# The first forgetting head is fetched while the projections still run, and its values are loaded straight beside their ones

## The chip, the cores and the metric

The kernel runs on 8 cores of one Trainium2 chip. Each core owns 256 of the 2048 tokens and computes the whole layer for them; nothing is exchanged between cores, each computes the keys and values that it needs itself. The metric is the device time in microseconds of the slowest core.

## The reference, cut to what matters

```
h = rmsnorm(x, pre_attn_g);  proj = h @ w_in
qa, ka, va, qb, kb, vb, f_logit = split(proj)
out_a = sliding-window attention with sinks (8 heads, 2 key heads)
F = cumsum(log_sigmoid(f_logit + b))                  # per head
out_b = softmax(qb.kb / 8 + F[t] - F[s], s <= t) @ vb # 8 forgetting heads, d = 64
x = x + rmsnorm(concat(out_a, out_b) @ w_out, post_attn_g)
h = rmsnorm(x, pre_ffn_g)
x = x + rmsnorm((gelu(conv_a(h @ w_a)) * conv_g(h @ w_g)) @ w_down, post_ffn_g)
```

Sizes: SEQ 2048, D 1024, HEAD_DIM 64, D_FF 2816, all float32. The change concerns `out_b`: how keys (kb), values (vb) and queries (qb) of the forgetting heads come into on-chip memory.

## The kernel before, in words

The program has four stages, each a Block of its own: at its end all engines meet, and the next one starts on all of them at once. They are `own_projections` (queries of the core's own 256 + 2 tokens, keys and values of the window), `keys_and_values`, `forgetting_attention` and `output_and_mlp`.

**keys_and_values** goes through the sequence in 8 blocks of 256 tokens. A block has 8 chunks of TensorE's work (4 for values, 4 for keys), a chunk has 4 quarters. The list `STEPS` says which small tasks TensorE, VectorE, ScalarE and GpSimd do in each quarter, 256 quarters in all (`LAST`) and 9 more steps behind them. Tasks R, T, C, S, O and D are window attention of eight heads. Task X is one rough maximum for the forgetting heads: TensorE multiplies a key tile by the head's query, VectorE (L965) folds the result with its forget sums into `fox_top`; the last block's 16 X tasks are steps LAST - 7 to LAST + 8. All these tasks share three PSUM banks in turn: TensorE may fill a bank only when VectorE has read the task three turns back. GpSimd makes `p_lo` (L748) for tasks S, the last three of them in quarters 239, 240 and 241, which tasks O of quarters 246, 247 and 248 read. It also adds up the gates (L708 to 716), the last time in quarter 246.

In the last block the order of chunks is v0 v0 v1 v1 k0 k0 k1 k1, so the value projection ends four chunks before the key projection. SP stores every value tile in `v_all` (L634) and the keys, split in a high and a low part, in `k_parts` (L629), both in HBM.

**forgetting_attention** goes through 8 heads of 16 key tiles. For a tile TensorE makes scores (L1336, L1337, and a mask L1339 for the last three), ScalarE the exponential (L1244), and seven tiles later TensorE weighs the values (L1351). `value` is 128 wide, 64 values and 64 ones, so that a weighing also gives the sum of the weights. Before a head's scores, `fox_top` must be turned into a row: TensorE transposes (L1312, L1313), VectorE reduces (L1265, L1266), TensorE transposes again (L1318, L1319), VectorE writes the row (L1271). This is done for head h + 1 while head h is scored, and for head 0 at the start of the stage.

SP issues the loads in one order: queries of head 0, first half of the values of heads 0 and 1 (L1203), second half of the keys of head 0 (L1186), the other half of the values, the other queries (L1213), keys of head 1 (L1196), values of heads 2 and 3. ScalarE issues the first half of the keys of head 0. Then for each head from 2 on: keys as soon as the head two before it has been scored, one unit of `w_out` (L1222), and after every odd head the values of two heads. Keys go to two buffers, each with three loads of 512 KB into 64 partitions. Values land in `v_raw`, 128 floats for a token (two heads), and VectorE copies each head's half beside the ones (L1259). The keys of head 0 lie where the weights of the projection lay (`R1`), so they can be loaded only when that stage has ended. VectorE does `column`, `row` and the value copies in order: column 0, row 0, values of head 0 in two halves, then column 1.

Of the kernel before, what the change touches and what calls it, by code (L numbers as in the profile page):

```python
# [22 lines left out]
P = 128  # L23
# [40 lines left out]
FIRST_PARTS = 2 * (2 * S + NT * P + NT * HD)  # L64
# [426 lines left out]
def keys_and_values(nc, c, dram, R1, win):  # L491
# [25 lines left out]
    for b in range(NB):  # L517
# [13 lines left out]
    with ExitStack() as ctx:  # L531
# [53 lines left out]
        side, side_read = m.sem("side"), m.sem("side_read")  # L585
        q_in = [m.sem(f"q_in{i}") for i in range(2)]
# [24 lines left out]
        with nc.Block() as block:  # L611
            @block.sync
            def _(sp):
# [21 lines left out]

                sp.wait_ge(lo_done, KD)
# [9 lines left out]
                for n in range(N):  # L646
# [10 lines left out]
                    if i == 0 and b:  # L657
                        store_k(b - 1, 1)
                    if n == ends(b, "k0") + 1:
                        store_k(b, 0)  # L660
                    for h in range(2, H):
# [3 lines left out]
                for i in range(2):  # L665
                    sp.wait_ge(k_out[i], 32 * NB)
                    sp.wait_ge(v_out[i], 16 * NB)

            @block.gpsimd
            def _(pool):  # L670
# [162 lines left out]
            def _(dve):  # L833
# [133 lines left out]

                DO = {"R": rough, "S": shift, "X": fox_maximum, "D": divide}
                ONCE = {"T": column, "C": row, "F": forget, "N": rms, "B": broadcast}

# [41 lines left out]

                nc.vector.tensor_scalar(c["F_ref8"][:], acc[:, REF + 1], 1.0 / SCALE, None, ALU.mult)

            @block.tensor
            def _(pe):
# [107 lines left out]

                DO = {"R": rough, "S": score, "O": output, "X": fox_rough}
                ONCE = {"T": tops, "C": row, "F": forget, "N": means, "B": broadcast}

# [18 lines left out]
def forgetting_attention(nc, c, dram, R1):  # L1146
# [6 lines left out]
    with ExitStack() as ctx:  # L1153
        m = Space(nc, ctx, "fox")
        r1 = Carve(R1)
        k_hh = r1.cut(2, S)
        k_l1 = r1.cut(2, S)
        v_raw = m.sb("v_raw", [P, 2, NT, P])
        q_hl = m.sb("q_hl", [P, H, Q], F32R)
        q_h1 = m.sb("q_h1", [HD + 1, H, Q], F32R)  # L1160
        value = m.sb("value", [P, 2, NT, P])
# [9 lines left out]
        placed, first_in, made = m.sem("placed"), m.sem("first_in"), m.sem("made")  # L1171
        first_hi_done = m.sem("first_hi_done")
        k_in = [m.sem(f"k_in{i}") for i in range(2)]
        v_in = [[m.sem(f"v_in{i}{e}") for e in range(2)] for i in range(2)]
        v_done = m.sem("v_done")
# [6 lines left out]
        def load_half(engine, half, sem):  # L1182

# [661 lines left out]
```

## Time and profile before

| what | value |
|---|---|
| runs of the kernel before | 771.82 and 796.65 us, median 784.23 |
| profiled execution | 770.73 us, its slowest core 769.1 us from first to last instruction |
| spans of cores 0 to 7 | 758.4, 763.6, 769.1, 763.9, 761.8, 765.8, 759.0, 762.7 us |
| TensorE, VectorE, ScalarE, GpSimd busy (core 2) | 642.5, 465.1, 314.2, 111.2 us |
| keys_and_values ends, forgetting_attention starts | 387.5 us |
| forgetting_attention ends, output_and_mlp starts | 513.8 us |
| DMA over the span | 101.50 MB, 132 GB/s |

The profile is of one execution, and its rows are of the slowest core (core 2). PE is TensorE's matmuls, PEld its weight loads, DVE VectorE, ACT ScalarE, POOL GpSimd, SP the engine that issues most DMAs; q behind a name is the engine's own queue. In a row of the timeline the first number is the start in us, the second the duration of what is merged into it; in brackets stands the idle time before it and what ended it. In a row of the stretches, each engine's busy us stand with its instructions, then the granted TensorE clock (1.00 is 2.4 GHz, 0.50 is 1.2 GHz), the mean busy share of the 16 DMA engines and GB/s. A transfer counts for its whole duration in the share, so it can pass 1.

### The profile page before, as it was taken

The numbers are of one execution on the slowest core, as the hardware profiler recorded it, in microseconds if no ns is written. First come the engines' busy times: TensorE is split into PE (matmuls) and PEld (weight loads), VectorE is DVE, ScalarE is ACT, GpSimd is POOL, SyncE is SP. The second block draws the span as 40 slices with busy tenths as digits, with TensorE's granted clock in tenths as the row PEclk, the third lists the DMA queues.
The fourth block names the chain that finished last, engine by engine and source line by source line (L and its number), as shares of the span: only waits on it lengthen the run. The fifth ranks groups of instructions, "written<-read, shape, count | busy, mean of one in ns | idle before, by whom it ended". The sixth has DMA issues, their size and how long they took to land. (4 is left out here: it accounts for less than half of the span.)

```text
span 769.1 us, 14987 instructions; the slowest of 8 cores (758.4 to 769.1 us)
## 1 busy us (share of the span) xinstructions
PE 642.5 (84%) x4633; PEld 610.2 (79%) x4633; DVE 465.1 (60%) x859; ACT 314.2 (41%) x559; POOL 111.2 (14%) x155
## 2 busy tenths in 40 slices
PE   4664679898899889899936999979499999999991
PEld 3664579888798889889825888869389999999991
DVE  4775455666577686856711333237568888778855
ACT  4522415040323222221022566566636655556533
POOL 2311132222222313222220000000300000000001
PEclk9988689898989999899956999989799999999996
DMA  8597334150514142311179799627225756656401
GB/s 245 184 224 177 90 97 125 46 142 35 135 41 130 36 134 65 106 42 57 49 159 227 152 216 235 143 62 250 79 89 169 213 188 188 181 184 190 138 2 55
DMA packets 50091, 101.50 MB, mean 132 GB/s; under 512 B 4864, under 2 KB 32384, under 8 KB 47648
## 3 DMA queue, kind: packets, MB, share of 16 engines
q1 hardware_dynamic: 47600, 97.65, 46.6%
q10 hardware_dynamic: 2416, 2.90, 1.7%
q8 instruction: 41, 0.67, 0.4%
q14 instruction: 34, 0.28, 0.1%
HBM read 84.06 MB, written 16.47 MB: 131 GB/s over the span
## 5 line engine op out<-in xcount | busy, mean ns | idle before, releaser
L139 PE MATMUL mlp_units<-mlp_h_hi,all_parts 128*128 128x258 f32 x344 | 98.8, 287 | 10.0 <-POOL mlp_h_lo L1462 9.9
L1027 PE MATMUL kv_v<-all_parts,kv_x_hi 128*128 128x260 f32 x512 | 88.4, 296 | 14.1 <-DVE kv_x_lo L836 13.3
L140 PE MATMUL mlp_units<-mlp_h_lo,all_parts 128*128 128x258 f32 x344 | 98.0, 285 | 0.0
L141 PE MATMUL mlp_units<-mlp_h_hi,all_parts 128*128 128x258 f32 x344 | 97.7, 284 | 0.0
L1572 DVE TENSOR_TENSOR all_parts<-all_raw,all_parts 128x1024 fp32r<-128x1024 f32 x73 | 88.4, 1218 | 5.0 <-ACT all_parts L1488 5.0
L1027 PEld LDWEIGHTS kv_v<-all_parts,kv_x_hi 128*128 128x128 f32 x512 | 74.4, 198 | 15.3 <-issue 14.7
L1244 ACT ACTIVATE fox_prob<-fox_scores,attention_negF 128x258 f32<-128x258 f32 x128 | 60.1, 478 | 48.7 <-PE fox_scores L1337 39.5
L1351 PE MATMUL fox_o<-fox_prob,fox_value 128*128 128x258 f32 x256 | 79.4, 397 | 0.0
L139 PE MATMUL kv_k<-kv_x_hi,all_parts 128*128 128x256 f32 x256 | 79.0, 308 | 0.0
L1488 ACT ACTIVATE all_parts<-all_raw 128x1024 fp32r<-128x1024 f32 x73 | 76.2, 1047 | 4.2 <-PE mlp_units L141 4.2
L965 DVE SCALAR_TENSOR_TENSOR attention_fox_top<-kv_steps,kv_negF,attention_fox_top 128x258 f32<-128x258 f32 x120 | 56.6, 480 | 33.1 <-PE kv_steps L1119 29.8
L140 PE MATMUL kv_k<-kv_x_lo,all_parts 128*128 128x256 f32 x256 | 76.6, 299 | 0.0
L141 PE MATMUL kv_k<-kv_x_hi,all_parts 128*128 128x256 f32 x256 | 76.5, 299 | 0.0
L139 PEld LDWEIGHTS mlp_units<-mlp_h_hi,all_parts 128*128 128x128 f32 x344 | 65.4, 190 | 11.0 <-issue 10.9
L1336 PE MATMUL fox_scores<-fox_q_hl,all_parts 128*128 128x258 f32 x128 | 61.9, 483 | 13.5 <-DMA all_parts<-k_parts 13.3
L141 PEld LDWEIGHTS mlp_units<-mlp_h_hi,all_parts 128*128 128x128 f32 x344 | 66.0, 192 | 0.0
L140 PEld LDWEIGHTS mlp_units<-mlp_h_lo,all_parts 128*128 128x128 f32 x344 | 65.9, 192 | 0.0
L139 PEld LDWEIGHTS kv_k<-kv_x_hi,all_parts 128*128 128x128 f32 x256 | 53.3, 208 | 0.2
L140 PEld LDWEIGHTS kv_k<-kv_x_lo,all_parts 128*128 128x128 f32 x256 | 53.3, 208 | 0.1
L141 PEld LDWEIGHTS kv_k<-kv_x_hi,all_parts 128*128 128x128 f32 x256 | 53.2, 208 | 0.0
L1027 PE MATMUL kv_v<-all_parts,kv_x_lo 128*128 128x260 f32 x256 | 52.9, 289 | 0.0
L139 PE MATMUL mlp_y<-mlp_m_hi,all_parts 128*128 128x256 f32 x176 | 49.7, 283 | 0.0
(223 smaller groups left out, 1513.3 us busy)
## 6 DMA issues: line engine op xcount, KB each, us to landing
all_raw<-w_a SPq DMA_DIRECT2D x22, 512.0 KB, 3.9
all_raw<-w_g SPq DMA_DIRECT2D x22, 512.0 KB, 3.8
all_raw<-w_down SPq DMA_DIRECT2D x22, 512.0 KB, 3.8
all_parts<-k_parts SPq DMA_DIRECT2D x21, 512.0 KB, 9.5
all_raw<-xT SPq DMA_DIRECT2D x8, 1024.0 KB, 6.3
all_raw<-w_own SPq DMA_DIRECT2D x10, 512.0 KB, 10.5
v_all<-all_raw SPq DMA_DIRECT2D x16, 260.0 KB, 2.0
k_parts<-kv_k_hi SPq DMA_DIRECT2D x16, 256.0 KB, 2.2
```

Of the source, the lines that this page charges most:

```text
L139: nc.tensor.matmul(out, w_hi, x_hi, start=start, stop=False)
L140: nc.tensor.matmul(out, w_hi, x_lo, start=False, stop=False)
L141: return nc.tensor.matmul(out, w_lo, x_hi, start=False, stop=stop)
L965: nc.vector.scalar_tensor_tensor(out, ps_s[:, turn % BANKS, 0:Q], negF8[:, t, h:h + 1], out, ALU.add, ALU.max).then_inc(side_read, 1)
L1027: i = nc.tensor.matmul(ps_v[:, e, 0:VH], x[:, b % 2, k, t * P:(t + 1) * P], w[:, k, e * VH:(e + 1) * VH], start=first, stop=last)
L1244: nc.scalar.activation(prob[:, u % RING], ps_s[:, u % BANKS, 0:Q], ACT.Exp, scale=SCALE, bias=negF[:, t, h:h + 1]).then_inc(exp_done, 1)
L1336: nc.tensor.matmul(out, k_hh[:, h % 2, keys], q_hl[:, h], start=True, stop=False)
L1351: nc.tensor.matmul(out, value[:, h % 2, t], prob[:, u % RING], start=t == 0, stop=t == NT - 1).then_inc(weighted, 1)
L1488: nc.scalar.activation(w_hi[n % PARTS], raw[:, n % RAWS], ACT.Copy).then_inc(w_hi_done, 1)
L1572: nc.vector.tensor_tensor(w_lo[n % PARTS], raw[:, n % RAWS], w_hi[n % PARTS].bitcast(F32), ALU.subtract).then_inc(w_lo_done, 1)
```

## The change

It takes the first forgetting head's preparation out of `forgetting_attention` and puts it into the last block of `keys_and_values`:

- The weights' region `R1` is cut anew. In the part of the value weights, free once the last value projection is done, lie keys, values and queries of head 0 (buffer 0) and the queries of head 1; buffer 1 and the first parts of w_out lie in the part of the key weights.
- SP, at the start of chunk k0 of the last block (`first_head_early`): 3 loads of the keys of head 0 for the first 7 blocks, 6 loads of queries of heads 0 and 1, and, after GpSimd's two new memsets (`ones_done`), one load of 14 value tiles. Behind the store of k0 (`first_head_rest`): the last block's keys and two value tiles, copied from on-chip tiles by 3 and 2 DMAs. SP waits for all of them at the end of the stage.
- New tasks FT and FC of heads 0 and 1 (column and row) at LAST - 3 and LAST (head 0), LAST - 1 and LAST + 2 (head 1). F_ref8 is computed in the first of the FC tasks.
- In `forgetting_attention` nothing is loaded for head 0. SP's order is: keys of head 1, values of head 1 (after two memsets of buffer 1), 6 loads of the queries of heads 2 to 7 (193.5 KB each), then for each head from 2 on its keys, one unit of w_out, and its values, once the head two before it has been weighed.
- Values are loaded by one DMA a head, 64 floats for a token straight into `value`, whose rows are 128 floats; `v_raw` and VectorE's copies are gone. TensorE reads `value` as float32, as before.

```
@@ keys_and_values
+    for kind, after in (("FT", (4, 6)), ("FC", (7, 9))):
+        for h in range(2):
+            STEPS[LAST - H + 1 + after[h]].append((kind, h, 0))
...
+                def first_head_early():
+                    sp.wait_ge(v_done, NT)
+                    seen = slice(0, (NB - 1) * BLK)
+                    sp.wait_ge(k_out[0], 32 * (NB - 1))
+                    for tile, part in ((fox["k_hh"][0][0:HD, seen], 0), (fox["k_hh"][0][HD:P, seen], 0), (fox["k_l1"][0][0:HD, seen], 1)):
+                        sp.dma_start(tile.bitcast(F32), dram["k_parts"][part, 0, 0:HD, seen]).then_inc(fox["keys_in"], 16)
+                    for e in range(2):
+                        half = slice(e * HD, (e + 1) * HD)
+                        for tile, kind in ((fox["q_hl"][0:HD, e], 2), (fox["q_hl"][HD:P, e], 3), (fox["q_h1"][0:HD, e], 2)):
+                            sp.dma_start(tile.bitcast(F32), dram["q_parts"][kind, half, 0]).then_inc(fox["q_in"], 16)
+                    for i in range(2):
+                        sp.wait_ge(v_out[i], 16 * (NB - 1))
+                    sp.wait_ge(ones_done, 2)
+                    sp.dma_start(fox["value"][0][:, 0:BLOCK_T0, 0:HD].bitcast(F32),
+                                 dram["v_all"].rearrange("t p n -> p t n")[:, 0:BLOCK_T0, 0:HD]).then_inc(fox["values_in"], 16)
+                def first_head_rest():
+                    last = slice((NB - 1) * BLK, NB * BLK)
+                    sp.wait_ge(k_lo_done, (NB - 1) * 2 + 1)
+                    for tile, part in ((fox["k_hh"][0][0:HD, last], k_hi[0:HD, (NB - 1) % 2, 0]), (fox["k_hh"][0][HD:P, last], k_hi[0:HD, (NB - 1) % 2, 0]),
+                                       (fox["k_l1"][0][0:HD, last], k_lo[0:HD, 0, 0])):
+                        sp.dma_start(tile.bitcast(F32), part.bitcast(F32)).then_inc(fox["keys_in"], 16)
+                    sp.wait_ge(v_copied, NT)
+                    for t in range(TB):
+                        sp.dma_start(fox["value"][0][:, BLOCK_T0 + t, 0:HD].bitcast(F32), v_st[:, t, 0:HD]).then_inc(fox["values_in"], 16)
...
+                    if s == LAST - 4 * QUARTERS:
+                        pool.wait_ge(v_done, NT)
+                        pool.wait_ge(p_lo_done, sum(kind == "S" for steps in STEPS[:s + 1] for kind, _, _ in steps))
+                        nc.gpsimd.memset(fox["k_l1"][0][HD:HD + 1].bitcast(F32), 1.0).then_inc(ones_done, 1)
+                        pool.wait_ge(ones_done, 1)
+                        nc.gpsimd.memset(fox["value"][0][:, :, HD:].bitcast(F32), 1.0).then_inc(ones_done, 1)
+                        pool.wait_ge(ones_done, 2)
...
+                def fox_column(h):
+                    turn = TURN["FT", h, 0]
+                    dve.wait_ge(side, turn + 1)
+                    dve.wait_ge(side, TURN["FC", 0, 0] + 1 if h else TURN["C", H - 1, 0] + 1)
+                    tops = ps_s[:, turn % BANKS]
+                    nc.vector.tensor_reduce(col[:], tops[:, 0:2 * P].rearrange("p (a b) -> p a b", a=2), AX_X, ALU.max)
+                    nc.vector.tensor_reduce(col_halo[0:HALO, 0:1], tops[0:HALO, 2 * P:3 * P], AX_X, ALU.max).then_inc(side_read, 1)
...
@@ forgetting_attention, SP
+                def load_values(h):
+                    if h >= 2:
+                        sp.wait_ge(weighted, (h - 1) * NT)
+                    else:
+                        sp.wait_ge(made, 2)
+                    sp.dma_start(value[h % 2][:, :, 0:HD].bitcast(F32),
+                                 dram["v_all"].rearrange("t p n -> p t n")[:, :, h * HD:(h + 1) * HD]).then_inc(v_in[h % 2], 16)
+                load_keys(1)
+                load_values(1)
                 for e in range(2):
+                    for tile, kind in ((more_hl[0:HD], 2), (more_hl[HD:P], 3), (more_h1[0:HD], 2)):
+                        sp.dma_start(tile.rearrange("p (j e) q -> p e j q", e=2)[:, e].bitcast(F32),
+                                     dram["q_parts"][kind, e * HD:(e + 1) * HD, 1:]).then_inc(placed, 16)
                 for h in range(2, H):
                     load_keys(h)
                     for n in range((h - 2) * RAWS // (H - 2), (h - 1) * RAWS // (H - 2)):
                         sp.dma_start(c["weights"][:, n], dram["w_out"][n]).then_inc(c["weights_in"][n], 16)
+                    load_values(h)
...
@@ forgetting_attention, TensorE
-                tops(0)
-                row(0)
-                pe.wait_ge(made, 3)
                 for u in range(NU + LAG):
                     if u < NU:
                         h, t = HEAD_TILES[u]
                         score(u)
-                        if h + 1 < H:
+                        if 2 <= h + 1 < H:
@@ output_and_mlp
         w_hi = [c["first_parts"][:, 0]] + [r1.cut(UNIT) for _ in range(PARTS - 1)]
+        r1.at = WK_FLOATS
         w_lo = [c["first_parts"][:, 1]] + [r1.cut(UNIT) for _ in range(PARTS - 1)]
```

## Rows read from the trace of the kernel before

**Rows 1.** The page, engines busy; spans of the cores, the second slowest.

```profile
PE 642.5 (84%) x4633; PEld 610.2 (79%) x4633; DVE 465.1 (60%) x859; ACT 314.2 (41%) x559; POOL 111.2 (14%) x155
...
core 5: 765.8 us, clock 0.909
```

**Rows 2.** List of waits, 385 to 520 us: us in total, times, longest.

```profile
DVE fox_value L1259 <- DMA fox_v_raw<-v_all: 13.8, 2, 8.7
PE fox_scores L1336 <- DMA all_parts<-k_parts: 13.3, 3, 7.3
...
PE fox_tops L1318 <- DVE fox_col_halo L1266: 5.3, 2, 4.5
```

**Rows 3.** Timeline of TensorE: first matmul behind each stop, and the last weighings.

```profile
397.24 0.55 PE L1336 MATMUL fox_scores<-fox_q_hl,all_parts 128*128 128x258 f32 x1 [7.26 <-DMA all_parts<-k_parts]
...
405.92 0.58 PE L1318 MATMUL fox_tops<-all_ident,fox_col 128*1 128x128 f32 x2 [4.46 <-DVE fox_col_halo L1266]
...
419.92 0.55 PE L1336 MATMUL fox_scores<-fox_q_hl,all_parts 128*128 128x258 f32 x1 [4.66 <-DMA all_parts<-k_parts]
...
484.56 0.36 PE L1336 MATMUL fox_scores<-fox_q_hl,all_parts 128*128 128x258 f32 x1 [1.35 <-DMA all_parts<-k_parts]
...
507.41 3.65 PE L1351 MATMUL fox_o<-fox_prob,fox_value 128*128 128x258 f32 x16
```

**Rows 4.** Stretches of core 2: PE, PEld, DVE, ACT, POOL, clock, DMA share, GB/s.

```profile
387.00:397.00 10.00, 1.55 (x6) 0.59 (x6) 1.34 (x5) 0.00 (x0) 5.35 (x3) 0.50 0.69 126
397.00:401.00 4.00, 3.76 (x17) 3.71 (x18) 0.43 (x1) 2.90 (x6) 0.00 (x0) 0.50 1.08 253
...
404.00:409.00 5.00, 3.08 (x10) 2.30 (x11) 2.19 (x6) 0.48 (x1) 0.00 (x0) 0.55 1.13 213
406.00:411.00 5.00, 5.00 (x17) 3.91 (x17) 1.24 (x3) 1.10 (x3) 0.00 (x0) 0.50 1.17 225
411.00:415.00 4.00, 4.00 (x25) 3.58 (x23) 0.00 (x0) 2.25 (x6) 0.00 (x0) 0.96 0.97 210
436.00:459.00 23.00, 22.74 (x138) 20.08 (x137) 7.42 (x14) 14.78 (x31) 0.00 (x0) 1.00 0.99 229
439.00:444.00 5.00, 5.00 (x32) 4.34 (x31) 3.45 (x6) 3.10 (x8) 0.00 (x0) 1.00 1.01 220
444.00:446.00 2.00, 2.00 (x15) 1.86 (x14) 0.00 (x0) 1.35 (x3) 0.00 (x0) 1.00 0.94 282
447.00:449.00 2.00, 2.00 (x14) 1.83 (x13) 0.61 (x2) 1.25 (x3) 0.00 (x0) 1.00 1.22 291
460.00:462.00 2.00, 2.00 (x14) 1.85 (x12) 0.51 (x2) 0.98 (x3) 0.00 (x0) 1.00 0.97 94
```

**Rows 5.** Timeline of SP: the k0 store, and the keys of heads 3 to 5.

```profile
373.56 0.37 SPq L629 DMA_DIRECT2D k_parts<-kv_k_hi  x1
...
434.24 1.73 SPq L1196 DMA_DIRECT2D all_parts<-k_parts  x3
...
446.26 1.73 SPq L1196 DMA_DIRECT2D all_parts<-k_parts  x3
...
458.29 1.73 SPq L1196 DMA_DIRECT2D all_parts<-k_parts  x3
```

**Rows 6.** Timeline of VectorE: last maxima, then column and row of head 0.

```profile
380.98 5.60 DVE L965 SCALAR_TENSOR_TENSOR attention_fox_top<-kv_steps,kv_negF,attention_fox_top 128x258 f32<-128x258 f32 x11
...
388.55 0.42 DVE L1265 TENSOR_REDUCE fox_col<-fox_tops 128x2 f32<-128x256 f32 x1 [1.29 <-PE fox_tops L1313]
388.89 0.27 DVE L1266 TENSOR_REDUCE fox_col_halo<-fox_tops 2x1 f32<-2x128 f32 x1
390.09 0.48 DVE L1271 TENSOR_SCALAR fox_q_h<-fox_tops,attention_F_ref 1x258 fp32r<-1x258 f32 x1 [0.93 <-PE fox_tops L1319]
```

**Rows 7.** Timeline of GpSimd: memsets of both heads' buffers.

```profile
387.53 3.50 POOL L1231 MEMSET all_parts<- 1x4096 f32 x1 [4.98 <-POOLq L611]
391.15 1.85 POOL L1234 MEMSET fox_value<- 128x1024 f32 x2
```

More of the change, by code:

```diff
@@ L966, in fox_maximum, with fox_row @@
                                                        ALU.add, ALU.max).then_inc(side_read, 1)
+                def fox_column(h):
[5 more added lines that the diff above has]
+                    nc.vector.tensor_reduce(col_halo[0:HALO, 0:1], tops[0:HALO, 2 * P:3 * P], AX_X, ALU.max).then_inc(side_read, 1)
+                def fox_row(h):
+                    turn = TURN["FC", h, 0]
+                    if h == 0:
+                        dve.wait_ge(F_done, (REF // TB + 1) * (TB + 3))
+                        nc.vector.tensor_scalar(c["F_ref8"][:], acc[:, REF + 1], 1.0 / SCALE, None, ALU.mult).then_inc(ref_done, 1)
+                        dve.wait_ge(ref_done, 1)
+                    dve.wait_ge(side, turn + 1)
+                    nc.vector.tensor_scalar(fox["q_h1"][HD:HD + 1, h], ps_s[0:1, turn % BANKS, 0:Q], c["F_ref8"][0:1, h:h + 1], -1.0,
+                                            ALU.add, ALU.mult).then_inc(side_read, 1)
                 DO = {"R": rough, "S": shift, "X": fox_maximum, "D": divide}
-                ONCE = {"T": column, "C": row, "F": forget, "N": rms, "B": broadcast}
+                ONCE = {"T": column, "C": row, "F": forget, "N": rms, "B": broadcast, "FT": fox_column, "FC": fox_row}
                 low(0, 0)
@@ L1154, in forgetting_attention @@
         m = Space(nc, ctx, "fox")
[L1155 to L1161, printed above, removed]
+        k_hh, k_l1, value = fox["k_hh"], fox["k_l1"], fox["value"]
+        more_hl = m.sb("q_hl", [P, H - 2, Q], F32R)
+        more_h1 = m.sb("q_h1", [HD + 1, H - 2, Q], F32R)
+        q_hl = lambda h: fox["q_hl"][:, h] if h < 2 else more_hl[:, h - 2]
+        q_h1 = lambda h: fox["q_h1"][0:HD + 1, h] if h < 2 else more_h1[:, h - 2]
         prob = m.sb("prob", [P, RING, Q])
@@ L1181, in forgetting_attention @@
         half_of = lambda h: slice(h % 2 * HD, (h % 2 + 1) * HD)
-        def load_half(engine, half, sem):
-            cols = slice(half * S // 2, (half + 1) * S // 2)
-            for tile, part in ((k_hh[0:HD, 0, cols], 0), (k_hh[HD:P, 0, cols], 0), (k_l1[0:HD, 0, cols], 1)):
-                engine.dma_start(tile.bitcast(F32), dram["k_parts"][part, 0, 0:HD, cols]).then_inc(sem, 16)
         with nc.Block() as block:
@@ L1268, in row @@
                 def row(h):
[L1270 to L1271 removed]
+                    dve.wait_ge(rowT, h - 1)
+                    nc.vector.tensor_scalar(q_h1(h)[HD:HD + 1], ps_t[0:1, 0:Q], c["F_ref8"][0:1, h:h + 1], -1.0, ALU.add, ALU.mult).then_inc(row_done, 1)
                 def invert(h, e):
@@ L1335, in score @@
                     masked = t >= NT - WT
-                    nc.tensor.matmul(out, k_hh[:, h % 2, keys], q_hl[:, h], start=True, stop=False)
-                    i = nc.tensor.matmul(out, k_l1[0:HD + 1, h % 2, keys], q_h1[:, h], start=False, stop=not masked)
+                    nc.tensor.matmul(out, k_hh[h % 2][:, keys], q_hl(h), start=True, stop=False)
+                    i = nc.tensor.matmul(out, k_l1[h % 2][0:HD + 1, keys], q_h1(h), start=False, stop=not masked)
                     if masked:
@@ L1350, in weigh @@
                     pe.wait_ge(exp_done, u + 1)
-                    nc.tensor.matmul(out, value[:, h % 2, t], prob[:, u % RING], start=t == 0, stop=t == NT - 1).then_inc(weighted, 1)
-                tops(0)
-                row(0)
-                pe.wait_ge(made, 3)
+                    nc.tensor.matmul(out, value[h % 2][:, t].bitcast(F32), prob[:, u % RING], start=t == 0, stop=t == NT - 1).then_inc(weighted, 1)
                 for u in range(NU + LAG):
```

120 lines of the change are left out of this document (53 added, 67 removed).

## The prediction, made before the changed kernel was run

> **What bounds the kernel now.** The page has TensorE busy for 642.5 us, 84% of the span [rows 1], so I looked first for the places where it stands still, and read there what ended each wait. The list of waits for 385 to 520 us, the boundary into forgetting attention and that stage itself, names them [rows 2]: the scores matmul waited three times for keys (13.3 us in all, the longest 7.3), the second transposes of head 1 waited 5.3 us for VectorE, and VectorE in turn stood 13.8 us before two value copies, waiting for a DMA. So behind all of it stand transfers. The timeline puts them in order [rows 3]: the stage's first score comes at 397.24 us after 7.26 us of idleness; the head 1 transposes at 405.92 after 4.46 (VectorE is in order, and a value copy that lacks its data stands ahead of the column of head 1); head 1's first score at 419.92 after 4.66; head 6's at 484.56 after 1.35; the last weighing ends at 507.41 + 3.65 = 511.06. Each long stop costs twice. The table of stretches shows a granted clock of 0.50 (the 1.2 GHz level) from 406 to 411 us, behind the 4.46 us stop, with 17 matmuls in 5 us, where 411 to 415 at 0.96 has 25 in 4 us [rows 4]: 17 matmuls are worth 2.7 us at that pace, so the slow piece costs 2.3. Behind the 1.35 us stop the clock is still up: its matmul takes 0.36 us, those behind the long stops 0.55 [rows 3].
>
> Where no stop falls, SP asks for the next keys whenever a head has been scored: 434.24, then 446.26 [rows 5]. **A head is 12.0 us**, TensorE's own pace. Beside it the DMA share is 0.99 at 229 GB/s over 436 to 459 us [rows 4]. DMA is thus as full as TensorE here, and every transfer has to be priced.
>
> **DMA prices**, from stretches that hold nearly one kind of transfer [rows 4]. A head's keys (3 x 512 KB = 1.57 MB) at 220 GB/s: 7.1 us. One w_out unit (0.52 MB) at 282: 1.9. Values in today's pieces of 512 B, 291 GB/s: 1.8 us for 0.52 MB. Queries (rows of 1032 B), 213: 5.6 us for the 6 x 193.5 KB = 1.19 MB that the changed stage fetches. A load into an idle queue comes late: keys asked for at 458.29 [rows 5], only 94 GB/s in 460 to 462 us [rows 4], full rate from 462: 3.7 us.
>
> **The unknown price** is the new value load. It writes 64 floats beside the ones, so 2048 pieces of 256 B for each head where there were 1024 of 512 B for the same bytes. The near end is the same time per byte, 1.8 us; the far end of the plain cases is the same time per piece as today's, 1.8 x 16 / 1024 = 28 ns on each engine, 3.6 us. The nearest row, the same read with pieces of twice the size, stands behind both; I take the middle, 2.7. A price below 1.8 would need a small piece to be cheaper per byte than a large one, which nothing suggests; above 3.6 is a rival below.
> The Trainium skill, "DMA: Bandwidth & Descriptors", section "Why small descriptors are slow (HBM only)", gives a fixed overhead of about 3 cycles beside one cycle per 32 B; an estimate from it is 11 cycles for 256 B against 19 for 512, so 2.1 us, and the sum below would end 0.6 us earlier. No row here has such pieces in bulk.
>
> **Part 1: work moved into the end of the projections.** VectorE sets that end: the last eleven maxima run back to back from 380.98, 5.60 us [rows 6]. It now also reduces two heads' columns (2 x (0.42 + 0.27)) and writes two rows (2 x 0.48) there: 2.4 us. The column of head 1 must wait for the transposes of head 0's row, which TensorE can issue only once VectorE has read the maximum before: from the end of a column to the start of the row today is 389.16 to 390.09 [rows 6], 0.9 us. Together 3.3. F_ref8 only changes place. TensorE's twelve small transposes fill its waits. Block start then moves from 387.53 to 390.8.
> GpSimd's two memsets (half of 3.50 and half of 1.85, 2.7 us [rows 7]) go ahead of the last p_lo and the last forget sums. I cost them at nothing: the last p_lo is a task of quarter 241 and is read at quarter 248, and the forget sums, due at 246, are first needed by a maximum of 249. Without that cover they cost up to 2.7. SP's early fetches (3 keys, 6 queries, 1 value, then 3 + 2 copies from on-chip tiles) stand behind the last v_all store and ahead of the two last k_parts stores; SP waits there for the memsets, but what is behind it is due only at 373.56, the k0 store [rows 5], and the last 1.3 MB or so of its loads need some 6 us at the rates above. Their price on the path: 0 to 2.7.
>
> **Part 2: the first head.** Its data is there, and its tops and row are done, so scores start at block start. Eight scores at the low clock (17 matmuls in 4 us, rows 4, of which 16): 3.7 us with the start. Then eight tiles with weighing at 12.0/16 = 0.75, and 0.5 us more until the clock is up: head 1 could begin at 10.2 us after block start. SP asks for its keys at block start: 3.7 + 7.1 = 10.8. So **head 1 starts at +10.8**, a stop of 0.6. Its values follow at 13.5, needed at 10.8 + 5.3 (seven tiles later): hidden. The 0.9 + 1.8 us of memsets ahead of that load are hidden under the keys.
>
> **Part 3: what is late next, the keys of head 2.** In SP's order stand keys 1, values 1, the six query loads and then keys 2: 10.8 + 2.7 + 5.6 + 7.1 = 26.2. TensorE would be there at 10.8 + 12.0 = 22.8. A stop of 3.4 us, nearer to 4.66 than to 1.35, so I add the slow clock, 2.3. From then on a head wants 7.1 + 1.9 + 2.7 = 11.7 us of DMA beside 12.0 of TensorE: just enough, and evener than now, where two heads' values come together and delay the keys of head 6 (the 1.35).
>
> **Part 4: the copies leave VectorE**, 16 x 0.42 us; VectorE has slack in this stage, so only their order counted (in part 2).
>
> **The sum.** 390.8 + 26.2 + 2.3 + five heads (60.1) + the last head with its weighing (511.06 - 484.56 - 12.0 = 14.5) = 493.9, against 511.06: 17.2 us less. Nothing behind changes: w_lo only lies elsewhere. The profiled execution took 770.73 us, 1.6 beside its span. 770.7 - 17.2 = 753.5; the next core stands 3.3 us ahead [rows 1], and I take core 2 to keep the end. I say **754 us**. The median shown, 784.23, is the middle of two runs 25 us apart; the profiled execution stands with the faster (771.82), and my times are of that kind.
>
> **Rivals.**
> (a) *Small pieces are slow, and DMA becomes the bound.* If a 256 B piece cost twice what a 512 B piece does, values take 7.2 us and a head wants 16.2 of DMA against 12.0. Keys 2 land at 30.7, heads 2 to 6 go at 16.2, and the last head's values come 1.9 + 7.2 = 9.1 after its keys where 5.3 is free: 390.8 + 30.7 + 81.0 + 14.5 + 3.8 = 520.8, 9.7 us later than now, **780 us**. With v for the price, the end is 470.4 + 7v; it decides from v = 5.8 us, 45 ns a piece. For it: DMA share is 0.99 already. Against it: the pieces of 512 B run at 291 GB/s, faster than keys in rows of 8 KB at 220, so the count of pieces is not what limits now. 0.12.
> The Trainium skill, same page, "Specifications", says that below 512 B the DMA does read-modify-write; by that rule (a) holds.
> (b) *The seam is longer.* The memsets' 2.7 us come onto the path, and the first transfers run at the 126 GB/s seen in 387 to 397 us [rows 4], so the first keys take 12.5 instead of 10.8: 4.4 us, **758 us**. If the early loads miss the block's end, SP's last waits hold the barrier, with the same sign. For: that stretch is slow now. Against: it held many small requests, not three large ones. 0.22.
> (c) *Less is late.* Values cost 1.8 and the stop at head 2, then 2.5 us, does not lower the clock: 3.2 us better, **750 us**; with no stop at all at head 2 it is 390.8 + 10.8 + 72.1 + 14.5 = 488.2, so 748. For: 1.35 us of idleness left the clock up. Against: 4.46 and 4.66 took it down. 0.22.
>
> **How the numbers follow.** The forecast (751 to 757) has 0.44, and the three above 0.56. Range 747 to 774: below, case (c) with no stop; above, (b) and prices of a piece between mine and (a)'s; left out is the full (a) and little else. A measurement of this kernel tells about 2% (15.4 us, so 755.3) from no change. Under it lie (c) and two thirds of the forecast: faster 0.52. Slower by 2% would need 786 us, beyond (a): 0.04. The rest, 0.44, is within 2%, with (b), the last third of the forecast and most of (a).
>
> **What would show it.** Right: first score within 0.2 us of block start, that start at 390 to 391.5; a key wait below 1 us at head 1 and of 2 to 4 us at head 2, with a piece at 0.5 clock behind it; no wait for keys later; DMA share close to 1 in steady heads. Wrong: waits of some 4 us before every head, or weighings that wait for values (a); a block start beyond 392.5 (b); clock 1.0 from head 1 on (c).

## The result: 1.7% faster, 758.38 us

The changed kernel takes **758.38 us** as the median of 11 executions (lowest 753.31), the kernel before 769.74 as the median of 10 beside it. The ratio is **0.983, interval 0.980 to 0.986**, so about 12.9 us less. The profiled execution took 754.97 us. In some executions, most of them in the later sets, the cores of one die had a lower granted clock; the ratio above leaves these out, and since they lengthen what follows the forgetting stage (271 us instead of 258 in a repeat of the changed kernel) and not the two lengths used below, the experiments are compared by those lengths.

The page of the changed kernel, profiled on core 3: engines busy, two of its groups of instructions, and the DMA packets of the whole span.

```profile
PE 640.2 (85%) x4633; PEld 609.3 (81%) x4633; DVE 460.9 (61%) x843; ACT 313.8 (42%) x559; POOL 110.7 (15%) x156
...
DMA packets 58364, 101.51 MB, mean 135 GB/s; under 512 B 21328, under 2 KB 40848, under 8 KB 55920
...
L1396 PE MATMUL fox_o<-fox_prob,all_parts 128*128 128x258 f32 x256 | 78.1, 391 | 0.0
...
L1381 PE MATMUL fox_scores<-fox_q_hl,all_parts 128*128 128x258 f32 x96 | 45.8, 478 | 6.1 <-DMA all_parts<-k_parts 6.1
```

TensorE does the same work as before [rows 1], with less idle time. Of the 13.3 us of waits for keys and 5.3 us behind VectorE [rows 2], 6.1 us for keys are left. The timeline of TensorE on core 3 shows where they fall (start, duration, what; in brackets the idle time and what ended it):

```profile
388.65 0.55 PE L1381 MATMUL fox_scores<-all_parts 128*128 128x258 f32 x1 [1.75 <-PEq L617]
...
399.86 0.44 PE L1381 MATMUL fox_scores<-all_parts 128*128 128x258 f32 x1
...
417.92 0.55 PE L1381 MATMUL fox_scores<-fox_q_hl,all_parts 128*128 128x258 f32 x1 [5.68 <-DMA all_parts<-k_parts]
...
491.65 3.65 PE L1396 MATMUL fox_o<-fox_prob,all_parts 128*128 128x258 f32 x16
```

The first score comes at the stage's start, head 1 starts 11.2 us behind it without a stop, head 2 after a stop of 5.68 us, and the last weighing ends at 495.30. The clock follows the long stop, as it did before [rows 4]. These are stretches of core 3 (us; busy us and instructions of PE, PEld, DVE, ACT, POOL; granted clock, DMA share, GB/s):

```profile
410.00:412.00 2.00, 2.00 (x14) 1.72 (x12) 0.00 (x0) 1.03 (x4) 0.00 (x0) 1.00 1.10 238
...
418.00:420.00 2.00, 2.00 (x8) 1.73 (x9) 0.49 (x2) 0.48 (x1) 0.00 (x0) 0.50 1.50 206
420.00:422.00 2.00, 2.00 (x8) 1.81 (x7) 0.12 (x1) 0.48 (x1) 0.00 (x0) 0.50 0.63 146
422.00:424.00 2.00, 2.00 (x13) 1.76 (x13) 0.00 (x0) 1.35 (x3) 0.00 (x0) 0.96 1.04 225
...
436.00:448.00 12.00, 12.00 (x75) 10.77 (x74) 3.30 (x6) 7.27 (x17) 0.00 (x0) 1.00 1.05 215
```

Every core has this shape. I read two lengths on each: the **seam**, from the start of the last key matmul of the projections to the first matmul of the last stage, and the **stage**, from there to the start of the last weighings plus their duration. Medians of the eight cores (the kernel before has only the one trace that the rows are from):

| kernel | seam | stage | both, against before |
|---|---|---|---|
| before | 8.7 | 121.8 (119.5 to 123.9) | |
| changed | 11.1 | 105.4 (103.9 to 106.6) | -14.0 |
| changed, second and third profile | 11.1, 11.1 | 105.5, 105.4 | |
| values only | 8.7 | 118.0 | -3.8 |
| early head only | 11.0 | 107.9 | -11.6 |
| queries behind keys | 11.0 | 103.0 | -16.5 |
| no queries | 11.0 | 99.3 | -20.2 |
| pieces of 128 B | 11.0 | 113.0 | -6.5 |
| own column | 10.2 | 104.8 | -15.5 |
| queries early, w_out late | 11.1 | 100.2 | -19.2 |
| two loads | 11.0 | 104.9 | -14.6 |
| all orders | 10.2 | 99.2 (98.5 to 102.2) | -21.1 |

The last key matmul is itself pushed back by the new tasks ahead of it: from the start of the last but one k_lo (POOL, 370.12 us) to the stage it is 18.5 us on core 3 of the changed kernel, against 15.3 on core 2 of the kernel before, 3.2 more, of which the seam has 2.4. As medians of the eight cores it is 3.1 more, and counted from the last value matmul, 29.4 against 26.1, 3.3. So the net gain up to the last weighing is 16.4 - 3.1 to 3.3, about 13.2 us. Behind it the median core takes 258.4 us, 0.5 more than before; the executions say 12.9.

### The profile page after: what moved, and what is told of

The parts are those of the page before. It is cut to its first block and busy times, and to the rows that moved or that the text cites. A ratio compares the mean times of both kernels' runs of the same rounds, so it can differ in the third digit from the quotient of the medians.

```text
span 753.4 us, 14966 instructions; the slowest of 8 cores (745.3 to 753.4 us)
## 1 busy us (share of the span) xinstructions
PE 640.2 (85%) x4633; PEld 609.3 (81%) x4633; DVE 460.9 (61%) x843; ACT 313.8 (42%) x559; POOL 110.7 (15%) x156
## 5 line engine op out<-in xcount | busy, mean ns | idle before, releaser
L141 PE MATMUL mlp_units<-mlp_h_hi,all_parts 128*128 128x258 f32 x344 | 98.7, 287 | 10.2 <-POOL mlp_h_lo L1505 10.2
L1092 PE MATMUL kv_v<-all_parts,kv_x_hi 128*128 128x260 f32 x512 | 88.2, 296 | 14.5 <-DVE kv_x_lo L884 13.7
L1396 PE MATMUL fox_o<-fox_prob,all_parts 128*128 128x258 f32 x256 | 78.1, 391 | 0.0
L141 PEld LDWEIGHTS mlp_units<-mlp_h_hi,all_parts 128*128 128x128 f32 x344 | 65.3, 190 | 11.1 <-issue 11.1
L1381 PE MATMUL fox_scores<-fox_q_hl,all_parts 128*128 128x258 f32 x96 | 45.8, 478 | 6.1 <-DMA all_parts<-k_parts 6.1
```

The costliest lines, as they stand in the source:

```text
L141: nc.tensor.matmul(out, w_hi, x_hi, start=start, stop=False)
L1092: i = nc.tensor.matmul(ps_v[:, e, 0:VH], x[:, b % 2, k, t * P:(t + 1) * P], w[:, k, e * VH:(e + 1) * VH], start=first, stop=last)
L1381: nc.tensor.matmul(out, k_hh[h % 2][:, keys], q_hl(h), start=True, stop=False)
L1396: nc.tensor.matmul(out, value[h % 2][:, t].bitcast(F32), prob[:, u % RING], start=t == 0, stop=t == NT - 1).then_inc(weighted, 1)
```

## Experiments

The names in the table are used below. The first four ran on one chip (before: 788.66 us median), the next four on another (782.89), the last three on a third (789.41). The changed kernel itself ran again in the last two sets, and the table has its two lengths; in the first set neither it nor the kernel before was profiled.

### Which half of the change brings the gain

**Values only**: the kernel before, with the direct value loads and nothing else moved.

```
-sp.dma_start(v_raw[:, j % 2, ts], ... [:, ts, j * P:(j + 1) * P])       # two heads, 512 B pieces
+sp.dma_start(value[:, h % 2, :, 0:HD], ... [:, :, h * HD:(h + 1) * HD]) # one head, 256 B pieces
-                    values(h + 1, 0)
-                    values(h + 1, 1)
```

> The kernel before, with one part of the change alone: each head's values come by one load of 256 B pieces beside the ones, VectorE's copies and v_raw are gone; head 0 is still fetched at the start of the stage. Theory A (the gain comes from the seam, the direct values only change the price of a load, 2.3 us a head where two halves of 512 B pieces cost 1.8): the first stop of 7.3 us stays, the stop before the transposes of head 1 (4.5 us) shrinks or turns into a wait for values, the stop at head 1 stays: 1 to 5 us faster than before, ratio 0.994 to 0.999. Rival B (the copies in VectorE's order made the stops): most of the gain, ratio 0.985 or below.

Measured: 789.05 us (783.87 to 790.78), no difference from 788.66 that can be told; seam 8.7, stage 118.0. The timeline of TensorE on core 1:

```profile
389.65 0.55 PE L1314 MATMUL fox_scores<-fox_q_hl,all_parts 128*128 128x258 f32 x1 [4.87 <-DMA all_parts<-k_parts]
...
411.35 0.55 PE L1314 MATMUL fox_scores<-fox_q_hl,all_parts 128*128 128x258 f32 x1 [8.42 <-DMA all_parts<-k_parts]
```

The stop of the head 1 transposes (4.46 in [rows 3]) is gone, but head 1 now stands 8.42 us for its keys where the same core stood 4.06 before (4.66 on core 2); on the eight cores it is 5.9 to 9.4 against 3.0 to 5.7. The queue of transfers is what the head waits for; taking VectorE's copies out of the order moved most of the wait from one name to another. The stage is 3.8 us shorter, which is within Theory A's 1 to 5; the executions do not show it. Rival B's ratio of 0.985 is out.

**Early head only**: the changed kernel, but the values of heads 1 to 7 as before, in pairs through `v_raw` and VectorE's copies.

```
-load_values(1)
+for e in range(2):
+    load_values(0, e)      # pairs of heads in halves, as in the kernel before
...
+nc.vector.tensor_copy(own[:, h % 2, ts, 0:HD], v_raw[:, h // 2 % 2, ts, half_of(h)]).then_inc(v_done, 1)
```

> The changed kernel, with the other part alone: head 0 is fetched in the last block, but the values of heads 1 to 7 come as before, in pairs of heads by 512 B pieces, copied by VectorE. Theory A: nearly the whole gain, ratio 0.982 to 0.987, the stop at head 2 about 1 us longer than the 5.7 of the changed kernel, since 1.05 MB of values stand before the keys of head 2 instead of 0.52. Rival B (copies matter): ratio 0.993 or above, with stops before transposes of the next heads.

Measured: 779.27 us (777.97 to 780.65), 0.988 of before as a ratio of medians; seam 11.0, stage 107.9. On core 1:

```profile
417.68 0.36 PE L1402 MATMUL fox_scores<-fox_q_hl,all_parts 128*128 128x258 f32 x1 [4.03 <-DMA all_parts<-k_parts]
...
432.14 0.36 PE L1402 MATMUL fox_scores<-fox_q_hl,all_parts 128*128 128x258 f32 x1 [0.52 <-DMA all_parts<-k_parts]
```

So the early first head brings 11.6 of the 14.0 us, and the direct loads 2.4 on top of it. They bring 3.8 without it, though there the cores' ranges overlap (117.5 to 121.0 against 119.5 to 123.9), where those of the 2.4 do not (103.9 to 106.6 against 107.4 to 108.5). Three details went another way than expected: the ratio lies just above Theory A's 0.982 to 0.987; the stop at head 2 is 3.2 to 5.0 us (median 4.7, against 4.4 in the changed kernel), not 1 us longer than 5.7, which was core 3's alone; and on four cores a second transpose waits 0.6 to 1.6 us for VectorE, which is Rival B's sign in small.

### What makes the keys of head 2 late

**Queries behind keys**: of the six query loads only those of head 2 stay ahead of its keys.

```
+for tile, kind in ((more_hl[0:HD, 0], 2), (more_hl[HD:P, 0], 3), (more_h1[0:HD, 0], 2)):
+    sp.dma_start(tile.bitcast(F32), dram["q_parts"][kind, 0:HD, 1]).then_inc(placed2, 16)
 for h in range(2, H):
     load_keys(h)
+    if h == 2:             # the other queries: six loads here
```

> The changed kernel, with one thing reordered: only the queries of head 2 (3 x 64.5 KB) stand ahead of the keys of head 2, the other five heads' behind them. Theory A (the stop of 5.7 us at head 2 is the place of the six query loads, some 8 us of the queue, ahead of the keys of head 2): that stop falls below 2 us and the low clock behind it goes; a stop of 0 to 3 us may come at head 3. Ratio to before 0.972 to 0.978. Rival C (the transfers of the stage's first 40 us are short in sum, wherever they stand): the stop moves to head 3 at its full size, ratio 0.982 to 0.985 as the changed kernel.

**No queries**: the queries of heads 2 to 7 are not loaded at all; these heads are scored with the queries of heads 0 and 1.

```
-q_hl = lambda h: fox["q_hl"][:, h] if h < 2 else more_hl[:, h - 2]
+q_hl = lambda h: fox["q_hl"][:, h % 2]
```

> The changed kernel without the queries of heads 2 to 7: these heads are scored with those of heads 0 and 1, so 1.19 MB of loads are left out and the results of these heads are others. Theory A: the stop at head 2 goes (keys of head 2 land by 22 us after the stage's start instead of 29), ratio 0.970 to 0.976; this is the most that a better place of the queries can bring. Rival C: stop at head 2 of at least 2 us remains, because keys and values alone fill the time; ratio 0.979 or above.

Measured: queries behind keys 770.98 us (769.89 to 778.85), stage 103.0; no queries 768.65 (768.12 to 776.06), stage 99.3, on three cores 98.0 or 98.1. Core 1 of queries behind keys:

```profile
400.46 0.36 PE L1384 MATMUL fox_scores<-all_parts 128*128 128x258 f32 x1 [0.75 <-DMA all_parts<-k_parts]
...
421.03 0.67 PE L1399 MATMUL fox_o<-fox_prob,all_parts 128*128 128x258 f32 x2 [2.65 <-DMA all_parts<-v_all]
```

The stop in front of head 2 is gone in both. In the first, the moved queries now delay the values of head 2, and a weighing waits 2.65 us (1.6 to 3.1 on the eight cores). In the second nothing is late on those three cores; on three others head 1 waits 0.7 to 1.3 us for its keys. 98.0 is what is left when TensorE never stands behind head 1 (11.2 + 6 x 12.05 + 14.5 = 98.0). The whole stop at head 2, and the slow clock behind it, hang on the query loads: 105.4 - 99.3 = 6.1 us.

### What a small piece costs

**Pieces of 128 B**: each head's values in two loads of half rows, so 4096 pieces of 128 B.

```
+for e in range(2):
+    d = slice(e * HD // 2, (e + 1) * HD // 2)
+    sp.dma_start(value[h % 2][:, :, d].bitcast(F32), ... [:, :, h * HD:(h + 1) * HD][:, :, d])
```

> The changed kernel, one size changed: each head's values come by two loads of 32 floats a token, 4096 pieces of 128 B instead of 2048 of 256 B for the same bytes. Theory D (a piece costs a fixed part and a part by its length, 28 ns for 512 B and 18 for 256 B on each engine, so some 13 for 128 B): 3.3 us a head instead of 2.3, keys of head 2 one us later, a head then wants 12.3 us of DMA against 12.0: stage 106 to 108.5 us, ratio 0.984 to 0.989. Rival E (below 512 B each piece pays a second pass, and this is seen only when pieces are small enough): 5 us a head or more, DMA is the bound from head 3 on, stage 115 us or more.

Measured: 769.93 us (765.75 to 777.22), ratio 0.995 (0.988 to 1.002); stage 113.0, between what the two theories gave. What the DMA engines did shows why. First core 4 of this kernel, while values come in steadily, 443 to 444, 444 to 445, 445 to 446 us; the count under 512 B is that of the small pieces:

```profile
DMA packets 998, 0.13 MB, mean 134 GB/s; under 512 B 996, under 2 KB 996, under 8 KB 998
...
DMA packets 462, 0.06 MB, mean 59 GB/s; under 512 B 462, under 2 KB 462, under 8 KB 462
...
DMA packets 1489, 0.20 MB, mean 198 GB/s; under 512 B 1488, under 2 KB 1488, under 8 KB 1488
```

Then the changed kernel on core 3, 443 to 445 us:

```profile
DMA packets 1795, 0.48 MB, mean 242 GB/s; under 512 B 1788, under 2 KB 1788, under 8 KB 1795
```

In the changed kernel 1788 pieces of 256 B take 2 us: 18 ns for each on each of 16 engines, 2.3 us for a head's 2048. Pieces of 128 B come as fast as 1488 in 1 us, 11 ns; but between the first load's and the second's the flow falls to 462, and the timeline of SP on core 4 shows it standing in the issue of the two loads:

```profile
435.75 7.92 SPq L1278 DMA_DIRECT2D all_parts<-v_all  x2
...
443.76 2.69 SPq L1268 DMA_DIRECT2D all_parts<-k_parts  x3
...
448.41 9.12 SPq L1278 DMA_DIRECT2D all_parts<-v_all  x2
...
457.62 2.65 SPq L1268 DMA_DIRECT2D all_parts<-k_parts  x3
```

From head 3's keys on, requests for keys are 12.8 to 13.9 us apart on this core (12.5 to 15.4 on all, median 13.3) instead of 12.05: values take their place as a whole, pieces and gap, beside keys and w_out. Half the size costs neither the same time per piece nor the same per byte.

**Two loads**: the values of a head again in 256 B pieces, but by two loads of 1024 pieces, to see if a second load alone makes the gap.

```
+for e in range(2):
+    ts = slice(e * NT // 2, (e + 1) * NT // 2)
+    sp.dma_start(value[h % 2][:, ts, 0:HD].bitcast(F32), ... [:, ts, h * HD:(h + 1) * HD])
```

> The changed kernel with each head's values fetched by two loads, each of half of the tiles, in the same 256 B pieces: the number and size of the pieces are those of the changed kernel, only a second load stands behind the first. Theory I (the second load's pieces begin to flow 1 to 1.5 us after the first's have ended, as in the run with 128 B pieces): the five to six heads whose loads follow each other without a wait lose that each, though part of it is hidden behind the scores, and the last stage takes 107 to 111 us instead of 105.4. Theory J (the gap came with the number of pieces, 2048 in each load, and not with a second load): 105 to 106 us.

Measured: 775.76 us (770.49 to 795.76), beside 774.80 of the changed kernel; stage 104.9, Theory J by its sign, though just below its 105. On core 1, 440 to 443 us, the small pieces are 711, 861 and 471 in three successive us, without a dip. A second load is not what costs; the gap appeared only where the loads had 2048 pieces each. Why, no run tells.

### The seam

**Own column**: head 1 gets its own tile for its column, so that VectorE need not wait until head 0's column has been transposed.

```
+fox_col, fox_col_halo = m.sb("fox_col", [P, 2]), m.sb("fox_col_halo", [P, 2])
-dve.wait_ge(side, TURN["FC", 0, 0] + 1 if h else TURN["C", H - 1, 0] + 1)
+if h == 0:
+    dve.wait_ge(side, TURN["C", H - 1, 0] + 1)
```

> The changed kernel, one wait taken away by another buffer: the column of head 1 has tiles of its own, so its reduction no longer waits for the transposes of head 0's row. Theory F (of the 3.2 us by which the seam grew 0.7 to 0.9 is that wait, the rest VectorE's own work): from last key matmul to first score 10.2 to 10.4 us instead of 11.1, the stage itself unchanged, total 0.7 to 0.9 us less. Rival G (VectorE is held there by TensorE's transposes at the low clock anyway): no change, 11.0.

Measured: 774.43 us (767.01 to 779.86), ratio 0.989 (0.979 to 1.000), not to be told from the changed kernel's: the median even lies above the 767.99 of the changed kernel in the same set, so what follows is shown in the seam alone. The seam is 10.0 to 10.2 on all eight cores against 10.9 to 11.1. VectorE's timeline has the wait in the changed kernel (first two lines, core 3; the second is head 1's column):

```profile
379.31 0.98 DVE L1013 SCALAR_TENSOR_TENSOR attention_fox_top<-kv_steps,kv_negF,attention_fox_top 128x258 f32<-128x258 f32 x2
381.01 0.43 DVE L1021 TENSOR_REDUCE kv_col<-kv_steps 128x2 f32<-128x256 f32 x1 [0.72 <-PE kv_steps L1203]
381.35 0.27 DVE L1022 TENSOR_REDUCE kv_col_halo<-kv_steps 2x1 f32<-2x128 f32 x1
```

With its own tile (core 1) the column follows the maxima at once:

```profile
378.63 0.98 DVE L1014 SCALAR_TENSOR_TENSOR attention_fox_top<-kv_steps,kv_negF,attention_fox_top 128x258 f32<-128x258 f32 x2
379.52 0.41 DVE L1024 TENSOR_REDUCE kv_fox_col<-kv_steps 128x2 f32<-128x256 f32 x1
```

The shared tile costs 0.8 us of the seam (11.06 - 10.24 as medians), where the prediction had 0.9. Rival G is out. Stage 104.8 is no gain of its own: its cores range from 101.1 to 107.0.

### Better orders

**Queries early, w_out late**: queries of heads 2 and 3 join the early fetches, those of 4 to 7 stand behind the keys of head 2, and w_out goes to the end of the order but for two units.

```
-for tile, kind in ((fox["q_hl"][0:HD, e], 2), ...): sp.dma_start(tile.bitcast(F32), dram["q_parts"][kind, half, 0])
+for tile, kind in ((fox["q_hl"][0:HD], 2), ...):    # heads e and e + 2
+    sp.dma_start(tile.rearrange("p (j e) q -> p e j q", e=2)[:, e].bitcast(F32), dram["q_parts"][kind, half, 0:2])
-for n in range((h - 2) * RAWS // (H - 2), (h - 1) * RAWS // (H - 2)):
+for n in {5: (0,), 6: (1,)}.get(h, ()):
```

> A better order of the same loads: queries of heads 2 and 3 come with those of heads 0 and 1 in the last block of the projections, those of heads 4 to 7 behind the keys of head 2, and the units of w_out move to heads 5 and 6 and behind the last values, where DMA is idle in the changed kernel. Theory A (only order keeps TensorE waiting): no stop over 1 us in the stage, which takes 98 to 100 us as without those queries, ratio to before 0.971 to 0.976. Rival C (transfers are short in sum): stops of 2 us or more at heads 2 to 4, stage 102 us or more. Rival H: the units of w_out come late for the last stage, whose first matmul then starts more than 6 us after the last weighing.

Beside it the changed kernel ran again:

> The changed kernel once more, as the mark for the others of this set on the same chip. Ratio to before 0.98 to 0.986; on the undisturbed cores the forgetting stage takes 105 us from its first matmul to its last weighing (before 121), and from the last key projection matmul to the stage's first matmul it is 11.1 us (before 8.7).

Measured: 763.55 us (755.12 to 791.46), ratio 0.978 (0.959 to 0.996), stage 100.2; the changed kernel 767.99 (764.87 to 794.18), seam 11.1, stage 105.5, so the two lengths repeat within 0.1 us. Theory A's forecast of no stop over 1 us failed. On core 1 one stop is left, for the values that now stand behind six query loads (1.1 to 2.7 us on six of the cores):

```profile
415.25 0.67 PE L1400 MATMUL fox_o<-fox_prob,all_parts 128*128 128x258 f32 x2 [1.78 <-DMA all_parts<-v_all]
```

Rival H did not come: the last stage's first matmul starts 5.64 us after the last weighing, as in the kernel before and the changed kernel, so w_out is not late there.

**All orders**: the same, with these queries one place further back, behind the values of head 2, and with the own column.

```
 load_keys(2); load_values(2)
+six loads: queries of heads 4 to 7
```

> The changed kernel with the queries of heads 2 and 3 fetched before the last stage, those of heads 4 to 7 asked for behind the values of head 2, and column tiles of its own for head 1. Theory G (the stops left are those of late loads at the start of the stage, and the seam's 0.9 us is the shared column tile): seam 10.2 us, last stage 98 to 100 us, 0.970 to 0.977 of the kernel before, under both kernels. Rival (the queries behind the values of head 2 delay the keys of head 3, and the stop moves to that head): seam 10.2 us, last stage 100.2 us or more, with a stop of 1 us or more at head 3, ratio 0.977 or more.

On the same chip, the measure for it:

> The changed kernel once more, on the chip on which the two kernels after it run: last key matmul to the last stage's first matmul 11.1 us, the last stage 105.4 us as a median of the cores, ratio to the kernel before 0.983. It is the measure for the other two.

Measured: **769.67 us** (763.83 to 780.11) beside 774.80 (769.17 to 780.59) of the changed kernel and 789.41 (785.72 to 804.09) of the kernel before: ratios of medians 0.975 and 0.981. Seam 10.2, stage 99.2, against 11.1 and 105.4. On core 1 TensorE has no stop for a transfer from the first score to the last weighing. On five of the eight cores the rival's sign is there in small: head 3 waits 0.7 to 2.2 us for its keys, the longest on core 7, whose stage takes the 102.2:

```profile
416.96 0.55 PE L1389 MATMUL fox_scores<-all_parts 128*128 128x258 f32 x1 [2.20 <-DMA all_parts<-k_parts]
```

The timeline of SP on core 1; from 435.64 on it asks for keys at even steps:

```profile
404.92 4.21 SPq L1294 DMA_DIRECT2D fox_q_hl<-q_parts  x2
...
435.64 1.69 SPq L1273 DMA_DIRECT2D all_parts<-k_parts  x3
...
447.68 1.77 SPq L1273 DMA_DIRECT2D all_parts<-k_parts  x3
...
459.71 2.55 SPq L1273 DMA_DIRECT2D all_parts<-k_parts  x3
```

This is the best of the versions tried. Of the 7.1 us that it gains on the changed kernel in these two stretches, about 0.8 are the column's and 6.2 the order's, that of the queries and of w_out together; 5.1 show in the medians of the executions, whose ranges overlap. What w_out's place alone is worth wasn't tried.

## Why the prediction came close, point by point

**The seam, + 3.3.** Right in size: 3.1 to 3.3, with VectorE's added work 0.43 + 0.27 twice and 0.48 twice, and the wait for head 0's transposes, 0.8 by the own column. The position was not: the block starts at 388.6 us on core 3, not at 390 to 391.5, since another core was the slowest, and its last key matmul started at 377.6 us where core 2 had 378.9 before. A place in absolute time is a poor test; a length from a fixed event is a good one.

**Memsets and early fetches at nothing.** Right. The timeline of GpSimd has the memsets, and directly behind them the p_lo:

```profile
363.67 1.80 POOL L797 MEMSET all_parts<- 1x2048 f32 x1
365.59 0.96 POOL L799 MEMSET all_parts<- 128x1024 f32 x1
366.81 0.74 POOL L789 TENSOR_TENSOR kv_p_lo<-kv_prob,kv_p_hi 128x258 fp32r<-128x258 f32 x1 [0.27 <-POOL all_parts L799]
```

SP had stored k0 at 371.49 us and issued all its copies by 376.04; it stood idle until the last stores at 380.94.

**Head 1 at + 10.8 with a stop of 0.6.** Close: + 11.2 on core 3, no stop, and the clock stayed up. Part of it is luck, since both terms were off. The keys of head 1 moved until + 8.9 only (median of the last row's end on the 24 cores of three profiles of the changed kernel), 1.9 us earlier than the sum has them, and TensorE was ready at 11.2 where the sum has 10.2.

**Keys of head 2 at + 26.2, a stop of 3.4, slow clock 2.3.** The mechanism is right, and this is **the step that failed, in its size**. On the 24 cores they were used at + 26.4 to + 29.3, median 28.0, after a stop of 4.4 as the median (1.63 to 5.68), more than the 2 to 4 that the prediction named as its sign. The stop's own cost behind it was near the forecast: from the first score of head 2 to the next request for keys it is 431.83 - 417.92 = 13.9 us instead of 12.05, 1.9 us. The one core of the 24 whose stop was 1.63 us kept a granted clock of 1.00, and its stage took 101.7 us.

The sum has four marks on the way to the keys of head 2. Beside them, the end of the last row or piece of each load, counted from the first score, as medians of the 24 cores:

| mark | sum | measured |
|---|---|---|
| keys of head 1 | 10.8 | 8.9 |
| values of head 1 | 13.5 | 12.9 |
| queries | 19.1 | 19.2 |
| keys of head 2 | 26.2 | 26.5 |
| first score of head 2 | 26.2 | 28.0 |

So the bytes came nearly when the sum has them, with an early start and dearer values and queries (4.1 and 6.3 us from mark to mark, for 2.7 and 5.6) cancelling. **The term that is missing stands at the end**: from a load's last row to the matmul that waits for it pass 1.5 us as the median (1.1 to 2.7), and the sum has nothing there. The kernel before has the same, 1.3 us as the median of its stops for keys behind head 0. What the 1.5 us consist of, the traces do not tell. Core 1 of the changed kernel shows it plainly. The first row is its queries, at the price of the sum (213); in the second, 407 to 409 us, 112 of the packets are w_out's (184 - 72) and 6 larger ones, the last of the keys among them, are left; in the third, 409.7 to 411 us, no key row starts any more (the last ended at 409.59), and TensorE still waits:

```profile
395.00:399.00 4.00, 4.00 (x27) 3.66 (x26) 0.61 (x2) 2.55 (x6) 0.00 (x0) 1.00 1.13 214
...
DMA packets 190, 0.53 MB, mean 264 GB/s; under 512 B 72, under 2 KB 72, under 8 KB 184
...
DMA packets 1089, 0.31 MB, mean 239 GB/s; under 512 B 1080, under 2 KB 1080, under 8 KB 1089
...
411.00 0.55 PE L1381 MATMUL fox_scores<-fox_q_hl,all_parts 128*128 128x258 f32 x1 [3.98 <-DMA all_parts<-k_parts]
```

Core 3, the slowest, is later by another 1.3 us. Its DMA packets at 398 to 400, 402 to 404, 404 to 406 and 414 to 416 us:

```profile
DMA packets 1449, 0.39 MB, mean 193 GB/s; under 512 B 1448, under 2 KB 1448, under 8 KB 1448
...
DMA packets 379, 0.33 MB, mean 164 GB/s; under 512 B 71, under 2 KB 379, under 8 KB 379
...
DMA packets 324, 0.31 MB, mean 156 GB/s; under 512 B 21, under 2 KB 324, under 8 KB 324
...
DMA packets 89, 0.39 MB, mean 193 GB/s; under 512 B 10, under 2 KB 10, under 8 KB 76
```

First the values of head 1: 1448 pieces in 2 us, 2.8 for the load, against 2.7 in the sum. Then the queries: 156 to 164 GB/s, less than on most other cores. In the last stretch TensorE stands waiting for keys, while 66 of the 89 packets (76 - 10) are already w_out's: loads behind the keys in the order take part of the bandwidth before the keys have landed, which the sum, one load after the other, left out. What this sharing costs, no run isolates. Taking the queries out took the stop out.

**From then on no wait.** Right in the main, on core 3: 12.05 us a head at a DMA share of 1.05 and 215 GB/s. A small stop remained for head 7, which the forecast of none missed:

```profile
480.81 0.36 PE L1381 MATMUL fox_scores<-fox_q_hl,all_parts 128*128 128x258 f32 x1 [0.46 <-DMA all_parts<-k_parts]
```

From there to the end it is 14.5 us, as forecast.

**The value load at 2.7 (1.8 to 3.6).** 2.3 when heads run evenly, 2.8 at the start of the stage. The prediction's estimate from the Trainium skill ("DMA: Bandwidth & Descriptors", "Why small descriptors are slow (HBM only)") was 2.1. The steady heads are nearer to that than to my 2.7, the first load is not. An estimate by the same rule is 7 cycles for 128 B and 11 for 256 B, a ratio of 0.64, and 11 ns to 18 is 0.61.

**The sum.** 493.9 against 511.06 was 17.2 less, and 13.2 came. The stage was forecast at 103.1 us; the median core took 105.4 (core 3 106.6), 2.3 more, of which 1.8 are the late first score of head 2. The other part of the error is the base: the sum was made against core 2 of one execution, whose stage took 123.5 us where the median core took 121.8. So 1.7 us of the forecast gain were that core's bad luck. 2.3 + 1.7 = 4.0. The profiled execution (754.97) is inside the forecast's 751 to 757; the median, 758.38, is not, though inside the range.

**Rivals.** (a) Small pieces slow: refuted. It needed 45 ns a piece, and it is 18, and half the size costs less than that but for the gap. The Trainium skill ("DMA: Bandwidth & Descriptors", "Specifications") says that transfers under 512 B are read, modified and written; the doubled price that the prediction drew from it does not show in these loads, 18 ns for 256 B against 28 for 512 [rows 4]. (b) A longer seam, 758: its number came true without its mechanism; the memsets were off the path, and the last row of the first keys was in at + 8.9, not at 12.5. (c) Less late, 748 to 750: refuted, the clock fell behind head 2's stop on all but that one of the 24 cores, to 0.50 on core 3.

## What to carry to other kernels

When a queue of transfers is as full as the engine it feeds, moving work out of it early pays, and so does reordering it by what is needed next: here the place of the query and w_out loads was worth 6 us, more than the direct value loads (2.4 to 3.8). Let a sum of transfers end at the matmul and not at the last byte: 1.1 to 2.7 us lay between them here. Check a sum by its marks and not only by its end, since errors in it can cancel. Make the sum against the median core's length, not only the slowest core's.

## What the runs showed of the hardware

- A DMA piece of 256 B from HBM into on-chip memory took 18 ns on each of the 16 engines, one of 128 B as little as 11, one of 512 B 28. Half the size saves 7 to 10 ns: a fixed part and one for the bytes, as far as three sizes can tell.
- From a load's last row or piece to the matmul that waited for it passed 1.1 to 2.7 us (24 cores of the changed kernel).
- Two loads of 2048 pieces of 128 B in a row held the issuing engine for 5.3 to 12.5 us, and the flow dipped to 59 GB/s between them; two of 1024 pieces of 256 B did neither to that degree (1.0 to 6.2 us, no dip). In the changed kernel the query loads behind a value load of 2048 pieces held SP for 8.4 us. The DMA share was 1.10 meanwhile (392 to 400.4 us), but a hold is not free for what comes after it: in queries behind keys SP stood 8.56 us on core 1 and could ask for the keys of head 2 only at 400.77, and from 401 to 403 us the share was 0.39 at 63 GB/s. The first two lines are the changed kernel's, the others those of queries behind keys.

```profile
391.57 0.36 SPq L1276 DMA_DIRECT2D all_parts<-v_all  x1
391.98 8.40 SPq L1283 DMA_DIRECT2D fox_q_hl<-q_parts  x2
...
391.48 8.56 SPq L1282 DMA_DIRECT2D fox_q_hl<-q_parts  x2
...
400.77 1.77 SPq L1268 DMA_DIRECT2D all_parts<-k_parts  x3
...
401.00:403.00 2.00, 2.00 (x14) 1.83 (x12) 0.61 (x2) 1.18 (x3) 0.00 (x0) 1.00 0.39 63
```

- While queries (rows of 1032 B) were loaded, the DMA engines moved 216 GB/s as the median of the 24 cores (182 on core 3 to 233), and 213 in the kernel before [rows 4]; what makes cores differ is open.
